# Channel sums of squares in the lead-in: eight TensorE products replaced by running sums on VectorE and GpSimd and two products

## The chip, the cores and the metric

The kernel runs on all 8 cores of one Trainium2 chip. Each core computes 128 of the 1024 tokens from start to end, without exchange between cores. The time is that of the slowest core, in device microseconds.

## The reference

Two layers: an attention layer with three dilated windows, then a convolution layer. Only the first normalisation matters here: the root mean square of every token over its 1024 channels.

```python
def _rmsnorm(x, g):
    xf = x.astype(jnp.float32)
    y = xf * lax.rsqrt(jnp.mean(xf * xf, axis=-1, keepdims=True) + RMS_EPS)
    return (y * g.astype(jnp.float32)).astype(x.dtype)
...
    for i in range(DEPTH):
        h = _rmsnorm(x, pre_norm_g[i])
        ...
        if i % N_MIXERS == 0:
            y = _attention_branch(h, attn_w_in[j], attn_w_out[j], cos, sin)
```

`_attention_branch` projects h to queries, keys and values, turns queries and keys by cos and sin of the positions, and applies the windows.

## The kernel before

Channels lie on partitions, tokens along the free dimension. A core reads the 1024 tokens that its queries can see, as 8 chunks `x[k]` of 128 channels by 1024 tokens. The normalisation is put off: products are made of x times the gain, and the factor 1/rms of a token (`rstd`) is multiplied into the cos and sin tables later. So TensorE may start before the sums of squares exist, but no key can be turned before the tables are scaled.

The lead-in, with five engine programs that run each in its own order and wait on semaphores:

- SyncE starts the loads of x and of the first weights. After the weight Q0 it waits on `s_sum` and then loads weight V1 into a buffer that has served for squares; the masks and later weights are queued behind.
- ScalarE writes for each chunk the high part of x times gain (L870) and, two chunks behind (`LAG`), the square of a chunk (L874) into one of three buffers. Then comes the square root (L878), the sines (L881), the high part of a weight.
- VectorE writes the low part of each chunk (`low_part`, L1127: x times gain less the high part, two inputs in SBUF). Behind the last one comes a chain of 18 small instructions on 256 columns for the angles (`link`, L1136 to L1150), then the reciprocal of the root (L1153) and the product of the sine and cosine tables with it (L1157).
- GpSimd writes the columns of the queries (`keep.hq`, L980, 160 columns a chunk), and later the low parts of weights (L196).
- TensorE (`first_keys`) runs for each chunk six matmuls of 512 columns on the first weight (L148 to L150), six of 336 columns per chunk on the second (`second_group`), and for the squares of each chunk four matmuls with a matrix of ones (`sum_squares`, L631), which add over the partitions into `bank_o`. Each of these appears twice in the trace, as "x8". Behind all of it comes `spread(0)` (L643), which waits for the scaled tables (`s_tab`) and spreads them over the partitions.

All stages after that need the tables: VectorE turns keys and queries with them, and TensorE takes scores, transposes and further projections in a fixed order.

Of the kernel before, what the change touches and what calls it, by code (L numbers as in the profile page):

```python
# [22 lines left out]
ACT = mybir.ActivationFunctionType  # L23
ALU = mybir.AluOpType
# [4 lines left out]
SEQ, DM = 1024, 1024  # L29
KC = DM // P  # L30
# [4 lines left out]
NL = SEQ // RES  # L35
# [84 lines left out]
def wait(eng, sem, value):  # L120

    if value > 0:
        eng.wait_ge(sem, value)
# [110 lines left out]
def attention(nc, a, keep):  # L234
# [26 lines left out]
    with ExitStack() as ctx:  # L261
# [51 lines left out]

        squares = [rstd[:], keep.g.rearrange("p k n -> p (k n)")[:, 0:SEQ], w.raw[V1][:]]
        ANGLES = 2 + 2 * 8
# [14 lines left out]
        s_sq = m.sem("squared")  # L330
        s_sum = m.sem("squares_summed")
        s_std = m.sem("std_done")
        s_rstd = m.sem("rstd_done")
# [114 lines left out]
        with nc.Block() as block:  # L448
            @block.sync
            def _(sp):  # L450
# [9 lines left out]
                for i in (Q2, K0, Q1, V0, Q0):  # L460
                    w.load(sp, i)
                sp.wait_ge(s_sum, KC - 2)
                w.load(sp, V1)
# [17 lines left out]
            def _(pe):  # L481
# [112 lines left out]
                def first_keys():  # L594
# [13 lines left out]
                    for k in range(KC):  # L608
# [7 lines left out]
                        if k == 2:  # L616
                            sum_squares(0)
                            second_group(0)
                            sum_squares(1)
                            second_group(1)  # L620
                        elif k > 2:
                            sum_squares(k - 1)
                    sum_squares(KC - 1)
                    for k in range(2, KC):
                        second_group(k)

                def sum_squares(k):

                    pe.wait_ge(s_sq, k + 1)
                    for r in range(RES):  # L630
                        last = pe.matmul(bank_o[32 * r:32 * r + 32, 0:NL], keep.ones[:, 0:32], squares[k % 3][:, r * NL:(r + 1) * NL],  # L631
                                         start=k == 0, stop=k == KC - 1)
                    last.then_inc(s_sum, 1)
# [175 lines left out]
            def _(act):  # L809
# [55 lines left out]
                for k in range(KC + LAG):  # L865
# [5 lines left out]
                    if k >= LAG:  # L871
                        i = k - LAG
                        wait(act, s_sum, i - 2)
                        act.activation(squares[i % 3], x[i], ACT.Square).then_inc(s_sq, 1)  # L874

                act.wait_ge(s_consts, 16)
                act.wait_ge(s_sum, KC)
                act.activation(rstd_c, bank_o[:, 0:NL], ACT.Sqrt, scale=1.0 / DM, bias=keep.consts[:, 3:4]).then_inc(s_std, 1)  # L878
# [62 lines left out]
            def _(pool):  # L941
# [28 lines left out]
                for e in range(2):  # L970
# [4 lines left out]
                pool.tensor_copy(select.rearrange("p r (g i) -> p r g i", g=4),  # L975
                                 keep.ident.rearrange("p (r i) -> p r i", r=RES).unsqueeze(2).broadcast_to([P, RES, 4, 32])).then_inc(s_const, 1)
                pool.wait_ge(s_gain, 16)
                for k in range(KC):
                    pool.wait_ge(s_x[k], 16)
                    pool.tensor_scalar(keep.hq[:, k, :].rearrange("p (r n) -> p r n", r=RES), cols(x[k], *QUERIES), chan[:, PRE0, k:k + 1],  # L980
                                       None, ALU.mult).then_inc(s_hq, 1)
                pool.wait_ge(w.s_lo, 2)
                w.lo_part(pool, 2)
# [16 lines left out]
            def _(dve):  # L1000
# [122 lines left out]
                def low_part(k):  # L1123
# [3 lines left out]
                    dve.scalar_tensor_tensor(h[1][:, k, :], x[k], gain, f(h[0][:, k, :]), ALU.mult, ALU.subtract).then_inc(s_hlo, 1)  # L1127

                links = [0]
                for k in range(KC):  # L1130
                    low_part(k)
                    if k == 2:
                        w.lo_part(dve, 1)
                dve.wait_ge(s_pos, 16 * RES)
                dve.wait_ge(s_consts, 16)
# [795 lines left out]
```

## Time and profile before

| what | value |
|---|---|
| time, median of 2 runs | 617.69 us (615.66 to 619.72) |
| the profiled execution | 615.66 us, span of its slowest core (core 0) 613.9 us |
| spans of the 8 cores | 609.1 to 613.9 us |
| TensorE busy on core 0 | 594.8 us (97%) |
| VectorE, ScalarE, GpSimd busy on core 0 | 380.1, 267.5, 197.9 us |
| DMA | 84.75 MB, mean 138 GB/s |

The profiled execution is one of the two runs. About 1.8 us lie outside its span. The times of rows below are from the start of the span of core 0, where no other core is named.

### The profile page before, as it was taken

To read this page: it belongs to the slowest core of one execution; us is meant where nothing else is said; L and a number is where in the kernel's file an instruction comes from. 1 tells how busy PE (TensorE), PEld (TensorE's weight loads), DVE (VectorE), ACT (ScalarE), POOL (GpSimd) and SP (SyncE) were. 2 spreads that over 40 slices of the span, in tenths; PEclk is the share of its full clock that TensorE was granted. 3 is DMA by queue.
4 is the path that set the end of the run, shared out by engine and by line. 5 is a ranking of instruction groups with operands and counts; after the bars stand their busy time and mean duration, and the time that the engine had idled before them with its cause. 6 is when DMAs were issued, how large, how long until landed. Compare 5 with 4: busy or idle time off the path is not lost. (4 is left out here: it accounts for less than half of the span.)

```text
span 613.9 us, 12573 instructions; the slowest of 8 cores (609.1 to 613.9 us)
## 1 busy us (share of the span) xinstructions
PE 594.8 (97%) x4786; PEld 555.8 (91%) x4786; DVE 380.1 (62%) x955; ACT 267.5 (44%) x689; POOL 197.9 (32%) x219
## 2 busy tenths in 40 slices
PE   8999999999999999999999999999999899998988
PEld 6599899899899899999999989998889898987887
DVE  4768693694595496396397387454552424999432
ACT  5753244243334325316306306257550434888531
POOL 3328334325326317316325335000000100898010
PEclk9999999999999999999999999999999999999999
DMA  8966018008008107206305404364669946666561
GB/s 243 302 165 177 27 42 232 3 10 238 29 2 236 39 1 204 72 1 186 92 0 156 121 0 139 103 170 141 206 208 276 288 140 203 217 216 209 173 222 35
DMA packets 24876, 84.75 MB, mean 138 GB/s; under 512 B 3056, under 2 KB 4848, under 8 KB 24688
## 3 DMA queue, kind: packets, MB, share of 16 engines
q1 hardware_dynamic: 24816, 83.94, 45.9%
q8 instruction: 39, 0.64, 0.4%
q14 instruction: 21, 0.17, 0.1%
HBM read 83.41 MB, written 0.52 MB: 137 GB/s over the span
## 5 line engine op out<-in xcount | busy, mean ns | idle before, releaser
L148 PE MATMUL all_bank_p<-layer_h_hi,all_w_hi 128*128 128x336 f32 (+2 forms) x488 | 167.4, 343 | 0.9 <-DVE layer_h_lo L1127 0.9
L150 PE MATMUL all_bank_p<-layer_h_hi,all_w_lo 128*128 128x336 f32 (+2 forms) x488 | 161.2, 330 | 0.0
L149 PE MATMUL all_bank_p<-layer_h_lo,all_w_hi 128*128 128x336 f32 (+2 forms) x488 | 161.1, 330 | 0.0
L196 POOL TENSOR_TENSOR all_w_lo<-all_w_raw,all_w_hi 128x1024 fp32r<-128x1024 f32 x38 | 90.5, 2382 | 130.8 <-ACT all_w_hi L190 130.8
L148 PEld LDWEIGHTS all_bank_p<-layer_h_hi,all_w_hi 128*128 128x128 f32 x488 | 91.6, 188 | 10.0 <-issue 4.2
L150 PEld LDWEIGHTS all_bank_p<-layer_h_hi,all_w_lo 128*128 128x128 f32 x488 | 91.6, 188 | 5.7
L149 PEld LDWEIGHTS all_bank_p<-layer_h_lo,all_w_hi 128*128 128x128 f32 x488 | 91.7, 188 | 4.8
L830 ACT ACTIVATE at_x_or_values_and_prob<-at_x_or_values_and_prob,at_bias 128x520 f32<-128x520 f32 x32 | 23.4, 731 | 132.8 <-DVE at_bias L1083 132.8
L1018 DVE TENSOR_TENSOR at_rope_parts_or_mixed<-all_bank_p,all_sin 64x160 f32<-64x160 f32 (+3 forms) x120 | 70.1, 584 | 1.6
L959 POOL TENSOR_TENSOR at_keys<-at_rope_parts_or_mixed 128x512 f32<-128x512 f32 (+1 forms) x32 | 34.7, 1095 | 72.7 <-DVE at_rope_parts_or_mixed L1018 72.7
L1015 DVE TENSOR_TENSOR at_rope_parts_or_mixed<-all_bank_p,all_cos 128x512 f32<-128x512 f32 (+2 forms) x38 | 27.9, 735 | 44.3 <-PE all_bank_p L150 38.6
L520 PE MATMUL all_bank_p<-all_h_queries,all_w_raw 128*128 128x160 f32 x352 | 50.5, 300 | 0.0
L520 PEld LDWEIGHTS all_bank_p<-all_h_queries,all_w_raw 128*128 128x128 f32 x352 | 48.3, 190 | 0.0
L1642 POOL TENSOR_TENSOR ta_acc<-ta_acc,ta_tap 128x128 f32<-128x128 f32 x85 | 35.5, 457 | 37.4 <-ACT ta_tap L1547 37.2
L842 ACT ACTIVATE at_x_or_values_and_prob<-all_bank_t,at_rstd_of_keys 128x80 f32<-128x80 f32 (+1 forms) x128 | 30.8, 322 | 36.2 <-PE all_bank_t L570 35.9
L190 ACT ACTIVATE all_w_hi<-all_w_raw 128x1024 fp32r<-128x1024 f32 x40 | 42.1, 1053 | 3.3 <-DMA all_w_raw<-w 2.8
L1747 DVE SCALAR_TENSOR_TENSOR all_bank_o<-ta_u,all_chan,all_bank_o 128x128 f32<-128x128 f32 x131 | 35.8, 349 | 0.0
L850 ACT ACTIVATE at_deep_prob<-all_bank_t,at_rstd_of_keys 64x20 f32<-64x20 f32 x128 | 34.8, 272 | 1.2
L1631 POOL MEMSET ta_warm<- 128x1 f32 x1 | 0.1, 98 | 96.9 <-POOLq L448 96.9
L1547 ACT ACTIVATE ta_tap<-ta_u,all_chan 128x128 f32<-128x128 f32 x85 | 30.0, 395 | 0.6 <-POOL ta_acc L1642 0.3
L1090 DVE TENSOR_SCALAR at_x_or_values_and_prob<-at_x_or_values_and_prob,at_den 128x456 f32<-128x456 f32 x32 | 27.7, 865 | 1.1
L825 ACT ACTIVATE at_v_turned_in<-at_v_turned_in 128x64 f32<-128x64 f32 x16 | 4.1, 257 | 54.5 <-PE all_bank_p L150 30.4
(270 smaller groups left out, 1080.5 us busy)
## 6 DMA issues: line engine op xcount, KB each, us to landing
all_w_raw<-w SPq DMA_DIRECT2D x136, 512.0 KB, 5.1
all_w_raw<-xt SPq DMA_DIRECT2D x8, 512.0 KB, 4.2
at_x_or_values_and_prob<-xk SPq DMA_DIRECT2D x5, 512.0 KB, 8.2
ta_pp_weights<-pw SPq DMA_DIRECT2D x1, 1024.0 KB, 7.1
all_h_queries<-xq SPq DMA_DIRECT2D x1, 640.0 KB, 10.2
all_cos<-xk SPq DMA_DIRECT2D x1, 512.0 KB, 13.0
all_sin<-xk SPq DMA_DIRECT2D x1, 512.0 KB, 13.5
at_deep_prob<-xk SPq DMA_DIRECT2D x1, 512.0 KB, 14.6
```

Of the source, the lines that this page charges most:

```text
L148: pe.matmul(out, lhs[0], rhs[0], start=first, stop=False)
L149: pe.matmul(out, lhs[0], rhs[1], start=False, stop=False)
L150: return pe.matmul(out, lhs[1], rhs[0], start=False, stop=last)
L190: act.activation(self.hi[n % NW][:], self.raw[SPLIT[n] % NRAW][:], ACT.Copy).then_inc(self.s_hi, 1)
L196: eng.tensor_tensor(self.lo[n % NW][:], self.raw[SPLIT[n] % NRAW][:], f(self.hi[n % NW][:]), ALU.subtract).then_inc(self.s_lo, 1)
L520: last = pe.matmul(out[:, 0:NQ], w.whole(i, k), keep.hq[:, k, :], start=k == 0, stop=k == KC - 1)
L842: act.activation(probT[0:rows, s % 2, i * NROW:(i + 1) * NROW], bank_t[0:rows, at + i * NROW:at + (i + 1) * NROW], ACT.Copy, scale=rcol[0: ...
L850: last = act.activation(to, source, ACT.Copy, scale=rcol[rows, r:r + 1])
L959: pool.tensor_tensor(keys[g][:, to], cos_part, sin_part, ALU.add).then_inc(s_rot, 1)
L1018: last = dve.tensor_tensor(by_sub_residue(sin_part[there, 0:n], c), by_age(src[here, 0:n], c), sin[here], ALU.mult)
L1642: pool.tensor_tensor(sums[n % 2][:], sums[n % 2][:], tap[g % len(tap)][:], ALU.add).then_inc(s_padd, 1)
L1747: dve.scalar_tensor_tensor(dst, src, wk, dst, ALU.mult, ALU.add).then_inc(s_dtap, 1)
```

## The change

Squares of even chunks are added up by VectorE in the buffer of chunk 0, those of odd chunks by GpSimd in the buffer of chunk 1: three additions of 128x1024 each. The squares of chunks 2 to 7 go to two buffers, one for the even and one for the odd, so ScalarE waits for the addition before the last one of the same parity. TensorE adds over the channels only the two sums, behind four of the eight `second_group` steps. SyncE's wait ahead of V1 is now on the even additions.

```diff
-        squares = [rstd[:], keep.g.rearrange("p k n -> p (k n)")[:, 0:SEQ], w.raw[V1][:]]
+        square_sums = [rstd[:], keep.g.rearrange("p k n -> p (k n)")[:, 0:SEQ]]
+        squares = square_sums + [w.raw[V1][:], zsil.rearrange("p k n -> p (k n)")[:, 0:SEQ]]
...
-                sp.wait_ge(s_sum, KC - 2)
+                sp.wait_ge(s_even, KC // 2 - 1)
                 w.load(sp, V1)
...
                         if k == 2:
-                            sum_squares(0)
                             second_group(0)
-                            sum_squares(1)
                             second_group(1)
-                        elif k > 2:
-                            sum_squares(k - 1)
-                    sum_squares(KC - 1)
-                    for k in range(2, KC):
+                    second_group(2)
+                    second_group(3)
+                    sum_squares(0)
+                    sum_squares(1)
+                    for k in range(4, KC):
                         second_group(k)
 
-                def sum_squares(k):
+                def sum_squares(odd):
 
-                    pe.wait_ge(s_sq, k + 1)
+                    pe.wait_ge((s_even, s_odd)[odd], KC // 2 - 1)
                     for r in range(RES):
-                        last = pe.matmul(bank_o[32 * r:32 * r + 32, 0:NL], keep.ones[:, 0:32], squares[k % 3][:, r * NL:(r + 1) * NL],
-                                         start=k == 0, stop=k == KC - 1)
+                        last = pe.matmul(bank_o[32 * r:32 * r + 32, 0:NL], keep.ones[:, 0:32], square_sums[odd][:, r * NL:(r + 1) * NL],
+                                         start=odd == 0, stop=odd == 1)
                     last.then_inc(s_sum, 1)
...
-                        wait(act, s_sum, i - 2)
-                        act.activation(squares[i % 3], x[i], ACT.Square).then_inc(s_sq, 1)
+                        wait(act, (s_even, s_odd)[i % 2], i // 2 - 1)
+                        act.activation(squares[i if i < 2 else 2 + i % 2], x[i], ACT.Square).then_inc(s_sq, 1)
 
                 act.wait_ge(s_consts, 16)
-                act.wait_ge(s_sum, KC)
+                act.wait_ge(s_sum, 2)
...
+                def add_odd_squares(k):
+                    pool.wait_ge(s_sq, k + 1)
+                    wait(pool, s_odd, k // 2 - 1)
+                    pool.tensor_tensor(square_sums[1], square_sums[1], squares[3], ALU.add).then_inc(s_odd, 1)
+
                 pool.wait_ge(s_gain, 16)
                 for k in range(KC):
...
+                    if k % 2 == 1 and k > 3:
+                        add_odd_squares(k - 2)
+                add_odd_squares(KC - 1)
                 pool.wait_ge(w.s_lo, 2)
...
+                def add_even_squares(k):
+                    dve.wait_ge(s_sq, k + 1)
+                    wait(dve, s_even, k // 2 - 1)
+                    dve.tensor_tensor(square_sums[0], square_sums[0], squares[2], ALU.add).then_inc(s_even, 1)
+
                 links = [0]
                 for k in range(KC):
                     low_part(k)
                     if k == 2:
                         w.lo_part(dve, 1)
+                    if k % 2 == 0 and k > 2:
+                        add_even_squares(k - 2)
+                add_even_squares(KC - 2)
```

VectorE, from the low part of chunk 3 to the first instruction of the angle chain, before (`at_rstd`, `all_w_raw` and `at_silu_z` hold squares; `all_cos`, `all_sin` and `at_deep_prob` hold x of chunks 5, 6 and 7):

```order
L1127 SCALAR_TENSOR_TENSOR layer_h_lo<-at_x_or_values_and_prob,all_chan,layer_h_hi 128x1024 [waits at_h_hi_done] x2
L1127 SCALAR_TENSOR_TENSOR layer_h_lo<-all_cos,all_chan,layer_h_hi 128x1024 [waits at_h_hi_done]
L1127 SCALAR_TENSOR_TENSOR layer_h_lo<-all_sin,all_chan,layer_h_hi 128x1024 [waits at_h_hi_done]
L1127 SCALAR_TENSOR_TENSOR layer_h_lo<-at_deep_prob,all_chan,layer_h_hi 128x1024 [waits at_h_hi_done]
L1136 CAST at_rope_parts_or_mixed<-at_rope_parts_or_mixed 128x256 [waits at_constants_in,at_positions_in]
```

and changed:

```order
L1138 SCALAR_TENSOR_TENSOR layer_h_lo<-at_x_or_values_and_prob,all_chan,layer_h_hi 128x1024 [waits at_h_hi_done] x2
L1143 TENSOR_TENSOR at_rstd<-at_rstd,all_w_raw 128x1024 [waits at_squared]
L1138 SCALAR_TENSOR_TENSOR layer_h_lo<-all_cos,all_chan,layer_h_hi 128x1024 [waits at_h_hi_done]
L1138 SCALAR_TENSOR_TENSOR layer_h_lo<-all_sin,all_chan,layer_h_hi 128x1024 [waits at_h_hi_done]
L1143 TENSOR_TENSOR at_rstd<-at_rstd,all_w_raw 128x1024 [waits at_even_squares_added,at_squared]
L1138 SCALAR_TENSOR_TENSOR layer_h_lo<-at_deep_prob,all_chan,layer_h_hi 128x1024 [waits at_h_hi_done]
L1143 TENSOR_TENSOR at_rstd<-at_rstd,all_w_raw 128x1024 [waits at_even_squares_added,at_squared]
L1155 CAST at_rope_parts_or_mixed<-at_rope_parts_or_mixed 128x256 [waits at_constants_in,at_positions_in]
```

An addition stands now behind the low part of chunk 4, of chunk 6 and of chunk 7, so ahead of the low parts of chunks 5 and 7 and of the angle chain.

GpSimd, from the queries of chunk 5 to its first low part of a weight, before:

```order
L980 TENSOR_SCALAR all_h_queries<-all_cos,all_chan 128x160 [waits at_x_in5]
L980 TENSOR_SCALAR all_h_queries<-all_sin,all_chan 128x160 [waits at_x_in6]
L980 TENSOR_SCALAR all_h_queries<-at_deep_prob,all_chan 128x160 [waits at_x_in7]
L196 TENSOR_TENSOR all_w_lo<-all_w_raw,all_w_hi 128x1024 [waits all_w_hi_done,all_w_lo_done]
```

and changed:

```order
L988 TENSOR_SCALAR all_h_queries<-all_cos,all_chan 128x160 [waits at_x_in5]
L983 TENSOR_TENSOR all_gated<-all_gated,at_silu_z 128x1024 [waits at_squared]
L988 TENSOR_SCALAR all_h_queries<-all_sin,all_chan 128x160 [waits at_x_in6]
L988 TENSOR_SCALAR all_h_queries<-at_deep_prob,all_chan 128x160 [waits at_x_in7]
L983 TENSOR_TENSOR all_gated<-all_gated,at_silu_z 128x1024 [waits at_odd_squares_added,at_squared] x2
L196 TENSOR_TENSOR all_w_lo<-all_w_raw,all_w_hi 128x1024 [waits all_w_hi_done,all_w_lo_done]
```

The first addition (chunk 3) stands ahead of the query columns of chunks 6 and 7, the other two (chunks 5 and 7) behind them and ahead of the weight.

TensorE, at the end of the eight chunks of the first weight, before (`all_bank_p` and `all_bank_s` take keys, `all_bank_o` the sums):

```order
L150 MATMUL all_bank_p<-layer_h_hi,all_w_lo 128x512
L631 MATMUL all_bank_o<-at_rstd,all_ones 32x256 x4
L631 MATMUL all_bank_o<-all_gated,all_ones 32x256 x4
L148 MATMUL all_bank_p<-layer_h_hi,all_w_hi 128x336
L149 MATMUL all_bank_p<-layer_h_lo,all_w_hi 128x336
L150 MATMUL all_bank_p<-layer_h_hi,all_w_lo 128x336
L148 MATMUL all_bank_s<-layer_h_hi,all_w_hi 128x336
```

and changed, two steps of the second weight later:

```order
L148 MATMUL all_bank_s<-layer_h_hi,all_w_hi 128x336
L149 MATMUL all_bank_s<-layer_h_lo,all_w_hi 128x336
L150 MATMUL all_bank_s<-layer_h_hi,all_w_lo 128x336
L634 MATMUL all_bank_o<-at_rstd,all_ones 32x256 x4
L634 MATMUL all_bank_o<-all_gated,all_ones 32x256 x4
L148 MATMUL all_bank_p<-layer_h_hi,all_w_hi 128x336
```

All sums over channels stand now at one place, and four steps of the second weight follow them where six did.

## Rows read from the trace of the kernel before

**Rows 1.** The page: busy time of each engine over the span

```profile
PE 594.8 (97%) x4786; PEld 555.8 (91%) x4786; DVE 380.1 (62%) x955; ACT 267.5 (44%) x689; POOL 197.9 (32%) x219
```

**Rows 2.** TensorE in order of time: start, duration (us), engine, line, out<-in, [idle before]

```profile
21.04 0.50 PE L148 MATMUL all_bank_p<-layer_h_hi,all_w_hi 128*128 128x512 f32 x1
22.64 0.64 PE L631 MATMUL all_bank_o<-at_rstd,all_ones 128*32 128x256 f32 x8
23.21 0.50 PE L148 MATMUL all_bank_p<-layer_h_hi,all_w_hi 128*128 128x512 f32 x1
29.59 0.61 PE L631 MATMUL all_bank_o<-all_gated,all_ones 128*32 128x256 f32 x8
30.14 0.42 PE L148 MATMUL all_bank_p<-layer_h_hi,all_w_hi 128*128 128x336 f32 x1
35.77 1.03 PE L643 MATMUL all_bank_t<-at_v_turned_in,at_x_or_values_and_prob 128*128 128x256 f32 x4
```

**Rows 3.** VectorE in order of time, same columns

```profile
13.84 1.23 DVE L196 TENSOR_TENSOR all_w_lo<-all_w_raw,all_w_hi 128x1024 fp32r<-128x1024 f32 x1 [0.61 <-ACT all_w_hi L190]
22.40 1.28 DVE L1127 SCALAR_TENSOR_TENSOR layer_h_lo<-all_sin,all_chan,layer_h_hi 128x1024 fp32r<-128x1024 f32 x1 [0.70 <-ACT layer_h_hi L870]
24.38 1.28 DVE L1127 SCALAR_TENSOR_TENSOR layer_h_lo<-at_deep_prob,all_chan,layer_h_hi 128x1024 fp32r<-128x1024 f32 x1 [0.70 <-ACT layer_h_hi L870]
25.59 0.29 DVE L1136 CAST at_rope_parts_or_mixed<-at_rope_parts_or_mixed 128x256 f32<-128x256 int32 x1
30.91 1.75 DVE L1153 RECIPROCAL at_x_or_values_and_prob<-at_x_or_values_and_prob 128x256 f32<-128x256 f32 x1 [0.49 <-ACT at_x_or_values_and_prob L878]
32.95 0.76 DVE L1157 TENSOR_TENSOR at_v_turned_in<-at_v_turned_in,at_x_or_values_and_prob 128x256 f32<-128x256 f32 x2 [0.28 <-ACT at_v_turned_in L881]
```

**Rows 4.** ScalarE in order of time, same columns

```profile
20.28 1.04 ACT L874 ACTIVATE at_rstd<-at_x_or_values_and_prob 128x1024 f32<-128x1024 f32 x1
22.27 1.04 ACT L874 ACTIVATE all_gated<-at_x_or_values_and_prob 128x1024 f32<-128x1024 f32 x1
30.34 0.47 ACT L878 ACTIVATE at_x_or_values_and_prob<-all_bank_o,all_consts 128x256 f32<-128x256 f32 x1 [3.14 <-PE all_bank_o L631]
```

**Rows 5.** GpSimd in order of time, same columns

```profile
18.25 0.68 POOL L980 TENSOR_SCALAR all_h_queries<-all_cos,all_chan 128x160 f32<-128x160 f32 x1
33.94 2.38 POOL L196 TENSOR_TENSOR all_w_lo<-all_w_raw,all_w_hi 128x1024 fp32r<-128x1024 f32 x1 [11.70 <-ACT all_w_hi L190]
```

**Rows 6.** GpSimd, then VectorE, in order of time, around 74 us

```profile
73.77 1.29 POOL L959 TENSOR_TENSOR at_keys<-at_rope_parts_or_mixed 128x512 f32<-128x512 f32 x1 [3.46 <-DVE at_rope_parts_or_mixed L1018]
...
73.92 1.40 DVE L1090 TENSOR_SCALAR at_x_or_values_and_prob<-at_x_or_values_and_prob,at_den 128x456 f32<-128x456 f32 x1
62.55 0.46 DVE L1090 TENSOR_SCALAR at_x_or_values_and_prob<-at_x_or_values_and_prob,at_den 128x456 f32<-128x456 f32 x1
```

**Rows 7.** GpSimd, then VectorE, in order of time, around 488 us

```profile
487.08 0.52 POOL L1627 TENSOR_TENSOR ta_y<-ta_y,ta_rstd 128x160 f32<-128x160 f32 x1 [6.22 <-DVE ta_rstd L1657]
...
487.03 1.35 DVE L1665 SCALAR_TENSOR_TENSOR ta_y<-ta_y,all_chan,ta_rstd 128x160 f32<-128x160 f32 x2
490.23 0.38 DVE L1665 SCALAR_TENSOR_TENSOR ta_y<-ta_y,all_chan,ta_rstd 128x160 f32<-128x160 f32 x1
```

**Rows 8.** Core 5: GpSimd, then VectorE, in order of time

```profile
14.44 3.03 POOL L980 TENSOR_SCALAR all_h_queries<-at_x_or_values_and_prob,all_chan 128x160 f32<-128x160 f32 x2 [1.51 <-DMA at_x_or_values_and_prob<-xk]
...
15.56 1.35 DVE L1127 SCALAR_TENSOR_TENSOR layer_h_lo<-at_x_or_values_and_prob,all_chan,layer_h_hi 128x1024 fp32r<-128x1024 f32 x1
```

**Rows 9.** TensorE on core 0, in order of time, near the end

```profile
594.56 5.70 PE L1404 MATMUL all_bank_s<-all_h_queries,all_w_raw 128*128 128x128 f32 x32 [1.87 <-DVE all_h_queries L1670]
```

**Rows 10.** Busy time in one window, columns as in its heading: core 0, then core 3

```profile
core 0: us, PE busy (x) PEld busy (x) DVE busy (x) ACT busy (x) POOL busy (x), PEclk, DMA share, GB/s
596.00:600.00 4.00, 4.00 (x24) 4.00 (x23) 0.74 (x4) 0.00 (x0) 0.00 (x0) 0.57 0.00 0
...
596.00:600.00 4.00, 4.00 (x39) 4.00 (x38) 1.66 (x6) 0.78 (x3) 0.00 (x0) 1.00 0.11 33
```

More of the change, by code:

```diff
@@ L331, in attention @@
         s_sum = m.sem("squares_summed")
+        s_even = m.sem("even_squares_added")
+        s_odd = m.sem("odd_squares_added")
         s_std = m.sem("std_done")
```

## Prediction

> **What bounds the kernel now.** I read the page first: TensorE is busy 594.8 of 613.9 us [rows 1], so over the whole span little but TensorE's own work and its few waits can give time back. The change touches only the first 36 us. There I read the five engines in order of time.
>
> TensorE first [rows 2]. From 21.04 to 23.21 us lies one chunk in the old order: six matmuls of 512 columns and the eight rows of the squares, 2.17 us. The squares take from 22.64 to 23.21, 0.57 us, and the first matmul behind them lasts 0.50 and not 0.40, so a chunk's squares cost about 0.6 to 0.75 us of TensorE. The last squares end at about 30.1, the six remaining steps of the second weight start at 30.14 and end at 35.77: 0.94 us a step. At 35.77 `spread(0)` starts and has not waited.
>
> Then what feeds it. VectorE writes the low part of chunk 6 from 22.40 and of chunk 7 from 24.38, each 1.28 us [rows 3]; so chunks arrive 1.98 us apart, and low part 7 is there at 25.66. TensorE is slower than that by 0.19 us a chunk. The angle chain runs from 25.59 to 30.42 (the reciprocal starts at 30.91 after 0.49 idle): 4.83 us. The root [rows 4] starts at 30.34, behind the squares; the reciprocal takes 1.75 us, the table products end at 32.95 + 0.76 = 33.71 [rows 3]. So the scaled tables are ready 2.06 us before TensorE asks for them at 35.77. The time at which `spread(0)` starts is what the rest of the kernel hangs on, since every key waits for the tables, and that is what I follow.
>
> **What is removed.** Six of eight squares' products leave TensorE. If nothing else were late, TensorE would have chunk 7's low part at 25.7, 1.4 us of matmuls, six steps of 0.94 (5.6) and two products (1.3): 34.0 us. So 1.7 us is the most that the removal can bring, as the low parts, not TensorE, then set the pace.
>
> **What is added.** Three additions of 128x1024 on VectorE, each like the subtraction of the same shape, 1.23 us [rows 3], and three on GpSimd, each like its subtraction, 2.38 us [rows 5]. Both have two inputs in SBUF. What the two engines do to each other decides the case. In [rows 6] a GpSimd instruction with SBUF inputs runs from 73.77 to 75.06, and the VectorE instruction that starts at 73.92 takes 1.40 us, where the same one alone takes 0.46. In [rows 7] the VectorE instruction is of the low part's kind, two inputs in SBUF: two of them take 1.35 us from 487.03 beside a GpSimd addition that lasts from 487.08 to 487.60; alone one takes 0.38. So VectorE stands still for the greater part of a GpSimd tensor addition. The other way: on core 5 two writings of query columns take 3.03 us on GpSimd from 14.44 [rows 8], where one alone takes 0.68 [rows 5], since low parts were running; VectorE's low part from 15.56 lasts 1.35 beside them, 0.07 longer. So GpSimd comes in between two VectorE instructions, and a short one holds VectorE hardly at all. I take for a GpSimd addition of 1024 columns 2.2 of its 2.38 us as blocked for VectorE (my estimate: in rows 6, 0.94 of 1.29 us was lost though VectorE came 0.15 late), and that the two take turns.
>
> The same rows bear on a rule. The Trainium skill, "SBUF — State Buffer", section "Who interferes with whom", says that the two engines share a pair of ports as an exclusive lock, which whoever comes first holds for its whole instruction, the other blocking fully. By that rule each of the two short column writings between the low parts would hold VectorE 0.55 to 0.68 us as well, some 1.2 us more than my sum; rows 8 with their 0.07 us speak against that for the short ones, rows 6 and 7 for it in the long ones. It stands below as a rival.
>
> **The walk, step by step** (time before in brackets):
> - VectorE adds chunk 2 at 19.7 to 20.9, then low part 5 to 22.1. TensorE is behind by then: nothing lost.
> - The square of chunk 3 ends at 20.28 + 1.04 = 21.32 [rows 4]. GpSimd is free (columns of chunk 5 end at 18.93 [rows 5]), asks, and gets in when low part 5 has been read, at 22.0: blocks until 24.2.
> - Low part 6 could start at 22.40; it goes on at 24.2 and ends at 25.4 (23.68): 1.7 late.
> - Addition of chunk 4 to 26.6, low part 7 to 27.85 (25.66): 2.2 late. In between GpSimd writes its two columns, until 27.1.
> - GpSimd's addition of chunk 5 blocks from 27.8 to 30.0. VectorE's addition of chunk 6 comes behind: 31.15.
> - The square of chunk 7 needs the buffer that this addition of chunk 5 frees: 30.05 to 31.1. GpSimd adds it from 31.15 to 33.6, and VectorE's angle chain, of which a first 0.3 us has got through, is blocked: its other 4.5 us run from 33.55 to 38.05 (30.42).
> - TensorE has the odd sum at 33.65, is through the products at 34.25 and through four steps (3.76) at 38.0. The root is there at 34.8. It is no longer what is late: the reciprocal is queued behind the chain, from 38.1 to 39.85 (32.66).
> - Table products to 40.7 (33.71). TensorE starts `spread(0)` at 40.7 (35.77).
>
> **The sum:** +4.9 us at `spread(0)`. VectorE is busy without a break from its first turn of keys on and its queue moves as a whole, TensorE's order behind it too, so I let all of it through to the end. SyncE's V1 load goes out at 31.2 and not at about 28, with the masks behind it; neither is wanted before 49 us, so that is free. GpSimd's first weight part, at 33.94 before [rows 5], moves behind the sines, about 5 us, as its reader does.
>
> Against the profiled execution that is 615.66 + 4.9 = 620.6 us; against the median of the two runs 617.69 + 4.9 = 622.6. I name 622.0, nearer to the median, since the profiled execution was the lower of the two.
>
> **Rivals.**
> - *Engines overlap freely* (additions at 1.23 and 2.38 us, nobody blocked). Then GpSimd adds chunk 3 until 23.74, chunk 5 from 25.4 to 27.8; square 7 ends at 28.9, its addition at 31.3; products to 31.95; four steps to 35.7; tables 31.95 + 3.5 = 35.5. Start of `spread(0)` 35.8: 617.7. For it: no row of the lead-in itself shows a long GpSimd instruction beside a low part. Against it: rows 6 and 7. Even here the buffer for square 7 eats the whole gain. 20%.
> - *Faster: TensorE's own work was the limit and its floor is met.* GpSimd's first addition blocks nothing and the odd sum is done by about 29.7, the time at which TensorE reaches it, so `spread(0)` starts at 34.0: 617.7 - 1.7 = 616.0. It decides on whether the three GpSimd additions and the square between the last two fit into 21.4 to 29.7, 8.3 us; they need 3 x 2.38 + 1.04 = 8.2 and the columns of two chunks (1.4). 9%.
> - *Whole-instruction lock.* The column writings hold VectorE too: 4.9 + 1.2, 623.8. 8%.
> - *TensorE's clock falls.* Near the end TensorE stands idle 1.87 us [rows 9], and in the 4 us behind it core 0 shows a granted clock of 0.57, so mostly the lower of its two levels, 1.2 and not 2.4 GHz, where core 3 after the same work has 1.00 [rows 10]: (1.00 - 0.57) x 4 = 1.7 us lost. In my walk TensorE idles about 1.9 us before chunk 6, 1.8 before the odd sum and 2.7 before `spread(0)`. A fall before 38 us costs nothing (there TensorE waits anyway and the loss only fills the last gap); one that reaches beyond 40.7 costs 1.7, two 3.4: 624.3 to 626. 17%.
> - *Slower by over 2%.* The same falls would have to come again in each of the eight head-pair stages because VectorE's lateness opens gaps there: 4.9 + 8 x 1.7 = 18.5, 636 us. It decides on gaps of TensorE of about 1.9 us behind `spread(0)`; rows of before show it busy 97%, so no. 2%.
>
> **How the numbers follow.** The forecast itself gets 44%, with the time between 619 and 624 for an error of 1 us in the turns and the two bases. The range reaches down to the two faster cases and up to the one with two falls: 616.0 to 626.5. Two per cent, 12.4 us, is about what a measurement of this kernel can tell from no change. Only the last rival crosses it upwards, none downwards: faster 1%, same 96%, slower 3%.
>
> **What would show it.** In the profile after: low part 6 lasting about 3 us instead of 1.28; the angle chain starting near 31 and standing still for over 2 us; `spread(0)` at 40 to 41 behind the table products of VectorE and not behind ScalarE's root; TensorE's waits on low parts and on GpSimd's sum adding up to over 5 us. I am wrong if GpSimd's additions and VectorE's low parts both keep their lengths while they overlap, or if `spread(0)` moves and the end does not.

## The result, and where the time went

The changed kernel takes 622.07 us (median of 15 runs), the kernel before 615.57 us (median of 14). The ratio is 1.010, with a 95% interval of 1.0073 to 1.0128: the change costs 6.2 us, between 4.5 and 7.9. Ratios, here and below, are of the executions in which no die of the chip was slowed down, while the medians are of all (one of the 15 took 669 us). On a second chip the unaltered change gave 1.010 again (1.0084 to 1.0115).

The profiled execution of the change has spans of 613.6 to 619.6 us; core 7 is the slowest. The page, against [rows 1]:

```profile
PE 592.4 (96%) x4738; PEld 555.2 (90%) x4738; DVE 391.8 (63%) x958; ACT 268.9 (43%) x689; POOL 208.2 (34%) x222
```

TensorE is busy 2.4 us less (each time on the slowest core) and the kernel became longer. The start of `spread(0)` (L643 before, L646 now) tells nearly all of it. I read it on all eight cores: before 35.3 to 36.6 us, median 35.6; now 40.9 to 44.6 us, median 41.9. That is +6.3 us at this point and +6.2 us at the end, so in the median nothing behind it gives back or adds much. Core by core the two do not go together: core 0 starts `spread(0)` 5.7 us later and its span is 0.2 us longer.

VectorE on core 0 of the change, in order of time (start, duration, engine, line, what), where [rows 3] stood before:

```profile
21.59 3.04 DVE L1138 SCALAR_TENSOR_TENSOR layer_h_lo<-all_sin,all_chan,layer_h_hi 128x1024 fp32r<-128x1024 f32 x1 [0.30 <-ACT layer_h_hi L873]
24.56 1.21 DVE L1143 TENSOR_TENSOR at_rstd<-at_rstd,all_w_raw 128x1024 f32<-128x1024 f32 x1
25.70 1.33 DVE L1138 SCALAR_TENSOR_TENSOR layer_h_lo<-at_deep_prob,all_chan,layer_h_hi 128x1024 fp32r<-128x1024 f32 x1
...
28.09 0.40 DVE L1155 CAST at_rope_parts_or_mixed<-at_rope_parts_or_mixed 128x256 f32<-128x256 int32 x1
...
28.91 2.57 DVE L1158 TENSOR_SCALAR at_rope_parts_or_mixed<-at_rope_parts_or_mixed 128x256 f32<-128x256 f32 x2
...
32.21 2.89 DVE L1165 SCALAR_TENSOR_TENSOR at_v_turned_in<-at_rope_parts_or_mixed 128x256 f32<-128x256 f32 x2
...
37.18 1.74 DVE L1172 RECIPROCAL at_x_or_values_and_prob<-at_x_or_values_and_prob 128x256 f32<-128x256 f32 x1
38.95 0.76 DVE L1176 TENSOR_TENSOR at_v_turned_in<-at_v_turned_in,at_x_or_values_and_prob 128x256 f32<-128x256 f32 x2
```

The low part of chunk 6 (21.59) takes 3.04 us and not 1.28, two small instructions of the angle chain 2.57 us (28.91) and two others 2.89 us (32.21), where such pairs took 0.5 and 0.75 before:

```profile
26.30 0.50 DVE L1139 TENSOR_SCALAR at_rope_parts_or_mixed<-at_rope_parts_or_mixed 128x256 f32<-128x256 f32 x2
...
27.52 0.75 DVE L1146 SCALAR_TENSOR_TENSOR at_v_turned_in<-at_rope_parts_or_mixed 128x256 f32<-128x256 f32 x2
```

These three places are GpSimd's three additions, on core 0 of the change:

```profile
20.61 2.95 POOL L983 TENSOR_TENSOR all_gated<-all_gated,at_silu_z 128x1024 f32<-128x1024 f32 x1
23.53 2.71 POOL L988 TENSOR_SCALAR all_h_queries<-all_sin,all_chan 128x160 f32<-128x160 f32 x1
26.22 2.44 POOL L988 TENSOR_SCALAR all_h_queries<-at_deep_prob,all_chan 128x160 f32<-128x160 f32 x1
28.63 2.50 POOL L983 TENSOR_TENSOR all_gated<-all_gated,at_silu_z 128x1024 f32<-128x1024 f32 x1
32.30 2.52 POOL L983 TENSOR_TENSOR all_gated<-all_gated,at_silu_z 128x1024 f32<-128x1024 f32 x1 [1.17 <-ACT at_silu_z L877]
```

The query columns between them take 2.71 and 2.44 us where one alone takes 0.68 [rows 5]: there it is GpSimd that is held. ScalarE cannot square chunk 7 before the addition of chunk 5 is over:

```profile
31.16 1.06 ACT L877 ACTIVATE at_silu_z<-at_deep_prob 128x1024 f32<-128x1024 f32 x1 [4.30 <-POOL all_gated L983]
```

TensorE stands for 3.66 us in front of the odd sum and then runs slowly. Its rows, where [rows 2] stood before, and two windows with the granted clock in the column ahead of the DMA share:

```profile
30.58 0.64 PE L634 MATMUL all_bank_o<-at_rstd,all_ones 128*32 128x256 f32 x8
34.88 1.08 PE L634 MATMUL all_bank_o<-all_gated,all_ones 128*32 128x256 f32 x8 [3.66 <-POOL all_gated L983]
...
36.33 0.48 PE L149 MATMUL all_bank_p<-layer_h_lo,all_w_hi 128*128 128x336 f32 x1
36.61 0.48 PE L150 MATMUL all_bank_p<-layer_h_hi,all_w_lo 128*128 128x336 f32 x1
...
41.50 1.02 PE L646 MATMUL all_bank_t<-at_v_turned_in,at_x_or_values_and_prob 128*128 128x256 f32 x4
```

```profile
34.00:36.00 2.00, 1.12 (x9) 0.32 (x9) 2.00 (x4) 0.00 (x0) 0.82 (x1) 0.50 1.00 326
36.00:38.00 2.00, 2.00 (x7) 2.00 (x8) 2.00 (x7) 1.89 (x3) 0.00 (x0) 0.50 0.14 55
...
40.00:42.00 2.00, 2.00 (x14) 1.95 (x14) 0.00 (x0) 0.00 (x0) 2.00 (x1) 1.00 0.00 0
```

From the matmul at 36.33 to the next are 0.28 us where it was 0.15 before; the granted clock is 0.50, the lower level of 1.2 GHz. It is 1.00 until 33 us, 0.56 from 33 to 34, within TensorE's wait, and 0.50 from there until nearly 40 us. The four steps from 35.89 to 41.50 take 5.6 us and not 3.8. Over 30 to 44 us all eight cores have a mean granted clock of 0.63 to 0.88; before it was 1.00 on all.

What delays `spread(0)` differs among the cores. On four of them (0, 2, 4, 5) the tables are ready (on core 0 at 39.71) and TensorE's slow steps end last, as above. On cores 3 and 6 GpSimd's last addition takes 5.01 us: it starts inside the angle chain and ends 2.2 us after the chain. VectorE's reciprocal then waits 4.04 us for ScalarE's root, and still TensorE's slow steps end last: on core 3 the tables are ready at 41.89 and `spread(0)` starts at 43.26. Core 3, GpSimd and then VectorE:

```profile
32.24 5.01 POOL L983 TENSOR_TENSOR all_gated<-all_gated,at_silu_z 128x1024 f32<-128x1024 f32 x1 [1.17 <-ACT at_silu_z L877]
...
32.16 0.75 DVE L1165 SCALAR_TENSOR_TENSOR at_v_turned_in<-at_rope_parts_or_mixed 128x256 f32<-128x256 f32 x2
...
34.58 0.48 DVE L1169 TENSOR_SCALAR at_v_turned_in<-at_v_turned_in 128x256 f32<-128x256 f32 x2
```

On cores 1 and 7, and on these alone, TensorE waits for the tables (1.1 us). Their product takes 2.95 us instead of 0.76 [rows 3], beside GpSimd's first low part of a weight. Core 7, VectorE and then GpSimd:

```profile
40.76 2.95 DVE L1176 TENSOR_TENSOR at_v_turned_in<-at_v_turned_in,at_x_or_values_and_prob 128x256 f32<-128x256 f32 x2
...
41.06 2.37 POOL L196 TENSOR_TENSOR all_w_lo<-all_w_raw,all_w_hi 128x1024 fp32r<-128x1024 f32 x1 [4.43 <-ACT all_w_hi L190]
```

### The profile page after: what moved, and what is told of

It reads as the page before. It is cut to its first block and busy times, and to the rows that moved or that the text cites. A ratio compares the mean times of both kernels' runs of the same rounds, so it can differ in the third digit from the quotient of the medians.

```text
span 619.6 us, 12487 instructions; the slowest of 8 cores (613.6 to 619.6 us)
## 1 busy us (share of the span) xinstructions
PE 592.4 (96%) x4738; PEld 555.2 (90%) x4738; DVE 391.8 (63%) x958; ACT 268.9 (43%) x689; POOL 208.2 (34%) x222
```

## Experiments

All times are ratios to the kernel before, run on the same chip. The chips differ by about 1% in absolute time, so whole times are compared only as ratios. "Start" is the start of `spread(0)`, median of the eight cores of the profiled execution, one for each run. The change's two traces, from two chips, differ in it by 1.2 us, so less than that tells nothing by itself.

| run | additions by | start (us) | ratio, 95% interval |
|---|---|---|---|
| before | none | 35.6 | 1 |
| the change | VectorE 3, GpSimd 3 | 41.9 | 1.010, 1.0073 to 1.0128 |
| the change again (e9) | the same | 43.1 | 1.010, 1.0084 to 1.0115 |
| e1 | VectorE 3, even chunks | 34.1 | 0.9983, 0.9967 to 0.9999 |
| e1 again (e11) | the same | 34.5 | 0.9966, 0.9952 to 0.9979 |
| e2 | GpSimd 3, odd chunks | 38.7 | 1.0052, 1.0036 to 1.0068 |
| e3 | VectorE 6 | 39.1 | 1.0094, 1.0056 to 1.0132 |
| e4 | the change and filler matmuls | 42.1 | 1.0090, 1.0061 to 1.0120 |
| e5 | none; 3 idle ones on GpSimd | 38.2 | 1.0032, 0.9993 to 1.0071 |
| e6 | the change, own buffer for square 7 | 42.5 | 1.0113, 1.0050 to 1.0177 |
| e7 | e3, GpSimd's weight part held back | 37.6 | 1.0021, 0.9995 to 1.0048 |
| e8 | e4, GpSimd's weight part held back | 40.6 | unclear |
| e10 | VectorE 2, steps moved into gaps | 34.8 | 0.9992, 0.9964 to 1.0019 |

### One half alone: e1 and e2

e1 leaves out GpSimd's additions; TensorE sums the odd chunks one by one again.

```diff
+                            sum_squares(1)
...
+                        elif k in (4, 6):
+                            sum_squares(k - 1)
...
+                    sum_squares(KC - 1)
                     sum_squares(0)
-                    sum_squares(1)
...
-                    if k % 2 == 1 and k > 3:
-                        add_odd_squares(k - 2)
-                add_odd_squares(KC - 1)
```

> Only VectorE's half of the change: it adds the even squares, GpSimd adds nothing, TensorE sums each odd chunk as before (four odd products and one for the even sum). Theory L (VectorE and GpSimd additions hold each other up): nothing of the loss is left; low part 6 keeps 1.28 us, spread(0) starts on the median core at 34.8 to 35.6 us (35.6 before, 41.9 with the change), time within 1 us of before. Theory W (the additions are simply too much work ahead of the angle chain, and would be without any holding): half of it stays, VectorE's part: chain 1.9 us later, spread(0) at 37.5 to 39, time +2 to +3 us.

Start 34.1 us, below the interval that either theory gave, and the only version whose interval lies below 1. Core 0, VectorE (low part 6, reciprocal, table product), then TensorE:

```profile
21.54 1.28 DVE L1142 SCALAR_TENSOR_TENSOR layer_h_lo<-all_sin,all_chan,layer_h_hi 128x1024 fp32r<-128x1024 f32 x1 [0.30 <-ACT layer_h_hi L876]
...
31.32 1.74 DVE L1176 RECIPROCAL at_x_or_values_and_prob<-at_x_or_values_and_prob 128x256 f32<-128x256 f32 x1
33.10 0.76 DVE L1180 TENSOR_TENSOR at_v_turned_in<-at_v_turned_in,at_x_or_values_and_prob 128x256 f32<-128x256 f32 x2
...
34.00 1.10 PE L649 MATMUL all_bank_t<-at_v_turned_in,at_x_or_values_and_prob 128*128 128x256 f32 x4
```

Low part 6 is 1.28 us again. Three products fewer on TensorE now pay 1.5 us, of the 1.7 that the prediction gave as the most. Theory W, by which the additions' work alone would make this version late, is out.

e2 is the mirror image: VectorE adds nothing, TensorE sums the even chunks.

```diff
+                            sum_squares(0)
...
+                        elif k in (3, 5, 7):
+                            sum_squares(k - 1)
...
-                    sum_squares(0)
...
-                    if k % 2 == 0 and k > 2:
-                        add_even_squares(k - 2)
-                add_even_squares(KC - 2)
```

> Only GpSimd's half: it adds the odd squares, TensorE sums each even chunk as before, VectorE adds nothing. Theory L: the greater part of the loss stays, since low parts 6 and 7 and the angle chain are still held by GpSimd's additions of 2.2 us each: low part 6 about 3 us, GpSimd's last addition ends between 33 and 37, spread(0) at 39 to 43 us, time +4 to +7 us. Theory W: GpSimd adds 3 x 2.38 us beside VectorE, the odd sum is ready at about 31.3, spread(0) at 36, time +0.5 us or less.

Start 38.7 us, a ratio of 1.0052: below the 39 that theory L had as its lower end, and far from W's 36; the time, +0.52% or 3.2 us, is also a little below L's 4 to 7. On three cores GpSimd's last addition takes 4.8 us. On core 0 low part 6, which would take 1.28 us, is held although VectorE has no additional work at all:

```profile
21.75 2.66 DVE L1144 SCALAR_TENSOR_TENSOR layer_h_lo<-all_sin,all_chan,layer_h_hi 128x1024 fp32r<-128x1024 f32 x1 [0.71 <-ACT layer_h_hi L875]
...
20.75 2.57 POOL L989 TENSOR_TENSOR all_gated<-all_gated,at_silu_z 128x1024 f32<-128x1024 f32 x1 [1.23 <-ACT at_silu_z L883]
```

e1 gains 1.5 us, e2 loses 3.1, and both together lose 6.3: VectorE's additions are worth having alone and cost 3.2 us more where GpSimd's are there too.

### The price of holding by itself: e5

The kernel before, with three additions of a scratch buffer on GpSimd that no other engine waits for.

```diff
+                    if k > 4:
+                        pool.tensor_tensor(idle, idle, idle, ALU.add).then_inc(s_idle, 1)
+                        pool.wait_ge(s_idle, k - 3)
```

> The kernel before with three more GpSimd instructions: additions of 128x1024 in a scratch buffer that nobody reads or waits for, behind the query columns of chunks 5, 6 and 7. No other engine gets work or a wait. Theory L (holding): each holds VectorE by about 2.2 us, low parts of 1.28 us become 3 to 3.5 us, low part 7 ends 2 to 5 us later, spread(0) at 37.5 to 40.5 us on the median core where it was 35.6, time +2 to +5 us. Theory W: nothing waits for them, spread(0) 35.6 us, time unchanged.

Start 38.2 us, 2.6 later than before, at a ratio of 1.0032 whose interval just reaches 1, so the loss is shown at the start and not in the time. Core 0, VectorE and then GpSimd:

```profile
19.64 2.79 DVE L1134 SCALAR_TENSOR_TENSOR layer_h_lo<-all_cos,all_chan,layer_h_hi 128x1024 fp32r<-128x1024 f32 x1 [0.70 <-ACT layer_h_hi L871]
22.35 1.42 DVE L1134 SCALAR_TENSOR_TENSOR layer_h_lo<-all_sin,all_chan,layer_h_hi 128x1024 fp32r<-128x1024 f32 x1
23.69 2.91 DVE L1134 SCALAR_TENSOR_TENSOR layer_h_lo<-at_deep_prob,all_chan,layer_h_hi 128x1024 fp32r<-128x1024 f32 x1
...
27.23 2.19 DVE L1146 TENSOR_SCALAR at_rope_parts_or_mixed<-at_rope_parts_or_mixed 128x256 f32<-128x256 f32 x2
...
34.75 2.92 DVE L1164 TENSOR_TENSOR at_v_turned_in<-at_v_turned_in,at_x_or_values_and_prob 128x256 f32<-128x256 f32 x2
...
19.45 1.89 POOL L987 TENSOR_TENSOR at_silu_z<-at_silu_z 128x1024 f32<-128x1024 f32 x1
...
22.95 2.57 POOL L987 TENSOR_TENSOR at_silu_z<-at_silu_z 128x1024 f32<-128x1024 f32 x1
...
27.33 1.94 POOL L987 TENSOR_TENSOR at_silu_z<-at_silu_z 128x1024 f32<-128x1024 f32 x1
...
34.92 2.46 POOL L196 TENSOR_TENSOR all_w_lo<-all_w_raw,all_w_hi 128x1024 fp32r<-128x1024 f32 x1 [5.66 <-ACT all_w_hi L190]
```

Two low parts take 2.79 and 2.91 us, a pair of the chain 2.19. Neither VectorE, ScalarE nor TensorE has more work or a further wait, so this is the holding alone, and it is shown. There is a fourth place that I had not put there: the table product takes 2.92 us, since the later tables meet GpSimd's weight part at 34.92.

### The other collision: e3 and e7

e3 has all six additions on VectorE.

```diff
-                    if k % 2 == 1 and k > 3:
-                        add_odd_squares(k - 2)
-                add_odd_squares(KC - 1)
...
-                    if k % 2 == 0 and k > 2:
-                        add_even_squares(k - 2)
-                add_even_squares(KC - 2)
+                    if k > 3:
+                        add_squares(k - 2)
+                add_squares(KC - 2)
+                add_squares(KC - 1)
```

> All six additions on VectorE, none on GpSimd; two sums, two products on TensorE as in the change. Theory L: VectorE has 3.7 us more work than in the change, but nobody holds it: low parts stay 1.28 us, chain ends at about 35.4, spread(0) at 37.5 to 38.5 us, so 3.5 to 4 us less than with the change and 2 to 3 us more than before. Theory W: more work on VectorE than in the change makes it later than the change: spread(0) at 42 us or more.

Start 39.1 us: less than the change, as theory L said, but 1 us later than its range, and the time, 1.0094, is no better than the change's. The ratio is larger than 3.5 us at the start explain (0.6%). More is lost behind the start: from there to the end of its span the median core takes 582.8 us, where e1, e2 and e4 on the same chip have 579.2 to 579.7. TensorE had waited 4.4 to 4.5 us for the tables on every core, and from 40 to 44 us the mean granted clock of the eight cores is 0.59, against 1.00, 0.99 and 0.95 in those runs. By these figures I estimate 1.7 us of the loss as the clock's, (1.00 - 0.59) x 4; the rest stays open. Core 0, VectorE's table product and GpSimd:

```profile
36.87 2.90 DVE L1175 TENSOR_TENSOR at_v_turned_in<-at_v_turned_in,at_x_or_values_and_prob 128x256 f32<-128x256 f32 x2
...
37.02 2.47 POOL L196 TENSOR_TENSOR all_w_lo<-all_w_raw,all_w_hi 128x1024 fp32r<-128x1024 f32 x1 [13.21 <-ACT all_w_hi L190]
```

ScalarE has the sines 1.3 us before the reciprocal is done, goes on to the high part of the weight, and GpSimd starts its low part 0.15 us behind VectorE's first table product. e7 holds this part back until the tables are scaled:

```diff
                 pool.wait_ge(w.s_lo, 2)
+                pool.wait_ge(s_tab, 1)
                 w.lo_part(pool, 2)
```

> All six additions on VectorE as in the run e3, and GpSimd's first low part of a weight waits until the tables are scaled. In e3 it started at 37.0 and the table product beside it took 2.90 us instead of 0.76. If that collision is the whole gap: table product 0.76 us again, tables ready at 37.6, spread(0) at 37.0 to 37.8 us (39.1 in e3), time 2 us less than e3. Rival: the product waits for the sines; spread(0) stays at 39.

Start 37.6 us, 1.5 us less than e3's. e3 and e7 ran on different chips, each beside the kernel before on its own: the ratio falls from 1.0094 to 1.0021. The table product on core 0:

```profile
36.77 0.76 DVE L1176 TENSOR_TENSOR at_v_turned_in<-at_v_turned_in,at_x_or_values_and_prob 128x256 f32<-128x256 f32 x2
```

On core 0 no instruction of VectorE's lead-in is held here, and yet the start is 2.0 us later than before: e1's three additions fit into the room that the tables had, and three more cost their full length (37.6 against 34.1, 3.5 us for three of 1.2). So work counts once that room is used up; it is not all of the change's loss.

### TensorE's clock: e4 and e8

e4 puts 16 matmuls of ones into TensorE's wait for the odd sum. They compute nothing that is used.

```diff
                     sum_squares(0)
+                    for i in range(NFILL):
+                        pe.matmul(bank_t[:, 0:P], keep.ones[:], keep.ones[:], start=True, stop=True)
                     sum_squares(1)
```

> The change with 16 matmuls of ones by ones (128 columns, about 0.22 us each) on TensorE between the two products of the sums, where it waits 3.7 to 6.1 us for GpSimd. They compute nothing that is used. Theory C (a fall of TensorE's clock behind that wait costs part of the loss): the four steps of the second weight behind the odd sum take 3.8 us instead of 5.6, spread(0) 1 to 2 us earlier on the cores whose additions end early (median 40 to 41), time 1 to 1.5 us less than with the change. Rival: the tables are what is late, spread(0) starts no earlier, no difference.

The clock did what was expected, the start did not. Core 0, TensorE, then the granted clock in two windows:

```profile
31.19 3.84 PE L628 MATMUL all_bank_t<-all_ones 128*128 128x128 f32 x32
34.96 0.64 PE L637 MATMUL all_bank_o<-all_gated,all_ones 128*32 128x256 f32 x8
...
36.09 0.32 PE L148 MATMUL all_bank_s<-layer_h_hi,all_w_hi 128*128 128x336 f32 x1
36.25 0.32 PE L149 MATMUL all_bank_s<-layer_h_lo,all_w_hi 128*128 128x336 f32 x1
...
42.09 1.10 PE L649 MATMUL all_bank_t<-at_v_turned_in,at_x_or_values_and_prob 128*128 128x256 f32 x4 [2.62 <-DVE at_v_turned_in L1179]
```

```profile
36.00:38.00 2.00, 2.00 (x15) 2.00 (x14) 2.00 (x7) 1.97 (x4) 0.00 (x0) 1.00 0.36 146
38.00:40.00 2.00, 1.47 (x10) 1.20 (x8) 1.97 (x3) 1.19 (x2) 0.67 (x1) 1.00 0.00 0
```

The clock stays at 1.00, matmuls are 0.15 us apart, the four steps end at 39.5 and not 41.5. But `spread(0)` starts at 42.09, behind a table product that takes 2.94 us on this core beside GpSimd's weight part. Cores 0, 2 and 7 have this collision, cores 1 and 3 an addition of 5.01 us. On the three with neither the start is 39.6 to 40.8 us, where the change has 40.9 to 41.8 on its four. By these the clock costs some 1 us where nothing else is late, no more than two traces differ by; in the median another delay came up in its place. e8 adds the line of e7 to e4:

> The run e4 (filler matmuls at the odd sum's wait) and the same guard on GpSimd's first low part. If clock and collision both cost and each hid the other: no core has a table product over 0.8 us, spread(0) follows the last product of the sums or the reciprocal: 39.5 to 40 us on cores whose last addition takes 2.5 us, 42 on those with 5.0, median about 40.2 (41.9 with the change, 42.1 in e4). Rival (TensorE's own steps are what is late): no change against e4.

Start 40.6 us, seven cores between 39.8 and 41.1 and one, with a last addition of 5.01 us, at 43.0. So clock and collision together are worth 1.3 to 2.5 us of the start (against 41.9 and 43.1), and in e4 the collision hid what the clock gave. The guard alone was not run in the change. The time itself is unclear: four runs lie between 619.9 and 640.3 us.

### The buffer of square 7: e6

```diff
-                        wait(act, (s_even, s_odd)[i % 2], i // 2 - 1)
+                        if i < KC - 1:
+                            wait(act, (s_even, s_odd)[i % 2], i // 2 - 1)
```

Square 7 is written to a free stretch of `rope`, and the last addition reads it there.

> The change, but the square of chunk 7 has a buffer of its own, so ScalarE need not wait until GpSimd has added chunk 5. If the buffer wait carries the loss: square 7 ends at about 27.9 and not 32.2, GpSimd's last addition starts at 31.1 and not 32.3, odd sum 1.2 us earlier, spread(0) near 40.6 (41.9 with the change). If turns between the engines carry it: GpSimd asks 1.2 us earlier but into the same run of VectorE instructions, and is let in early on some cores and only behind the angle chain on others; median of spread(0) 40.5 to 42, no measurable gain in time.

Start 42.5 us: no gain. The last addition starts 3.2 us after the cast began on every core (on core 0 at 32.55 for a cast at 29.36), where core 0 of the change shows 4.2 (32.30 for 28.09), and takes 2.4 us on every core. So the odd sum is there earlier by that count, but now it holds the chain right behind the addition before it, and the table product is held on all eight cores. Core 0, VectorE:

```profile
30.19 2.57 DVE L1160 TENSOR_SCALAR at_rope_parts_or_mixed<-at_rope_parts_or_mixed 128x256 f32<-128x256 f32 x2
32.68 2.63 DVE L1162 TENSOR_SCALAR at_rope_parts_or_mixed<-at_rope_parts_or_mixed 128x256 f32<-128x256 f32 x2
...
40.22 2.90 DVE L1178 TENSOR_TENSOR at_v_turned_in<-at_v_turned_in,at_x_or_values_and_prob 128x256 f32<-128x256 f32 x2
```

The wait for the buffer sets when the hold falls, not how long VectorE stands: the reciprocal starts 9.09 us after the cast began, here (38.45 for 29.36) and in the change (37.18 for 28.09). What the earlier odd sum gives TensorE is hidden by the held product. With 0.76 for 2.90 us there I estimate a start near 40.3; no run has this buffer together with the guard of e7.

### The change again, and a version that beats both

> The change itself, unaltered, beside the next two on one chip. Ratio to before 1.007 to 1.013 as on the first chip; spread(0) on the median core between 41 and 43 us.

Start 43.1 us, ratio as before. Four cores have the 5.01 us addition this time, where it was two: which engine gets in is not the same from run to run.

> The kernel of e1 once more (only VectorE's additions of the even squares, TensorE sums the odd ones), to see whether its 0.2% against before holds. If its 1.5 us at spread(0) arrive at the end: ratio 0.997 to 0.999 to before, and about 1.2% below the change on the same chip. Rival: the gain is taken back in the tail, ratio 1.000.

Ratio 0.9966, below 1 in both measurements; by that ratio 2.1 us less than before, and 8.5 us less than the change on that chip (613.77 against 622.27). The prediction's 1.7 us would be 0.3%. e1 is the version to keep.

e10 tried to get more out of it (the lines differ from those of e1):

```diff
-                        elif k in (4, 6):
+                        elif k in (3, 4):
+                            second_group(k - 1)
+                        if k in (4, 6):
                             sum_squares(k - 1)
-                    second_group(2)
-                    second_group(3)
-                    sum_squares(KC - 1)
-                    sum_squares(0)
+                    for i in (KC - 2, KC - 1, 0):
+                        sum_squares(i)
...
-                add_even_squares(KC - 2)
```

> As e1, but VectorE adds only chunks 2 and 4 (chunk 6 is a product of TensorE, so the angle chain starts 1.2 us earlier), and two of the second weight's steps run behind chunks 3 and 4, where TensorE waits for low parts. Worked out from e1's rows: last product of the sums at 29.7, tables at 33.2, TensorE there at 33.4: spread(0) 33.2 to 33.8 us (34.1 in e1, 35.6 before), ratio to before 0.996 to 0.998. Rival: the waits for low parts are too short to hold the steps, spread(0) 34.1 or later.

Start 34.8 us, ratio 0.9992: the rival, no better than e1. On core 0 the last product of the sums ends at 31.2 us and not 29.7, and the root waits for it; TensorE shows no more wait from 17.7 us on. There was less room between the chunks than I had taken, and the sixth product is one more on its path.

## Why the prediction was right, and where it wasn't

**The bound and the place.** Right in the median. `spread(0)` is the point on which the end hangs: +6.3 us there, +6.2 at the end; in e5 +2.6 there and 0.3% (2.0 us, with an interval from -0.4 to 4.4) at the end. e3 lost more behind it (+3.5 there, 0.94% at the end).

**VectorE and GpSimd hold each other.** Right, and now shown by e5. The terms: low part 6 was to end 1.7 us late by a hold of 2.2 us and took 3.04 us, 1.76 more than 1.28; a pair of the chain lost 2.1 us.

**The turns.** This step failed. "I take (...) that the two take turns": they don't. On cores 0 and 3 GpSimd's query columns waited through two VectorE instructions each, 2.7 and 2.4 us, so the addition of chunk 5 started at 28.63 and not 27.8, the addition of chunk 6 on VectorE was not held, and two of the three holds, not one, fell into the chain. Low part 7 was there at 27.03, 0.8 us earlier than in the walk, and the odd sum at 34.85, 1.2 later. On two cores of eight, and four when repeated, the last addition lost its turn for the whole rest of the chain, 5.01 us; there the root was late and the reciprocal waited for it, which the walk had ruled out ("It is no longer what is late").

**The table product.** This one failed too: "GpSimd's first weight part (...) moves behind the sines, about 5 us, as its reader does" cost it at nothing. I had looked only at its reader, not at whom it holds: 2.2 us of VectorE on cores 1 and 7, of which TensorE stands 1.1, and with e7 against e3 1.5 us of the start.

**The clock.** In the prediction it was a rival with 17%, and a fall before 38 us was to cost nothing, because TensorE would wait for the tables anyway. It fell on all eight cores, in or behind a wait of 3.6 to 6.1 us where I had 1.8, and on six cores the slow steps were the last thing to end: 5.6 us for 3.8. So what was to be seen, `spread(0)` at 40 to 41 behind VectorE's table products, came on two cores only. On core 0 those products ended at 39.71, 1.0 us before the walk's 40.7, and it was TensorE that started at 41.50. The fall was counted among the rivals and its price of 1.7 us fits; its place did not.

**The whole-instruction lock.** Low part 6 lost 1.76 us and two pairs of the chain 2.1 each beside additions of about 2.4 us. These held times agree with the exclusive lock of the Trainium skill ("SBUF — State Buffer", "Who interferes with whom"). The rival that took it for the short instructions as well did not come about: low part 7 took 1.33 us beside a query column, 0.05 more than alone, the cast 0.40 instead of 0.29, where whole instructions would have been 0.55 to 0.68 each.

**The sum.** +4.9 us was said, +6.2 measured (4.5 to 7.9); at `spread(0)` 4.9 against 6.3, and 7.5 in the repeat. That 622.0 lies so near to 622.07 is partly chance: the sum was 1.3 us short, and the base on which 622.0 rests (617.1, between the two that I had) was 1.5 us above the median of 14 runs. The sum itself has errors that cancel: VectorE's path came out 1.0 us too long on core 0, and TensorE's clock, the late root and the table product were left out. The most that the removal could bring, 1.7 us, held in e1 (1.5 and 1.1).

## What to carry to other kernels

Work moved to GpSimd is not priced by its own duration: ask what VectorE instructions will stand beside it (held here were ones with two SBUF inputs and, in the angle chain, 256-column ones with one), and give each such meeting most of the length of the GpSimd addition (here 1.8 to 2.2 us of 2.4). When a step is delayed, look also for what its delay brings it next to; here an unchanged instruction of GpSimd met an unchanged product of VectorE. And test a two-engine change by halves: here one half was a gain.

## What was not expected of the hardware

- GpSimd, once it waits, is let in ahead of some VectorE instructions and not ahead of others. On core 0 of the change it got in ahead of low part 7 and of the cast (1.33 and 0.40 us), but not between low part 6 and the addition behind it, nor between low part 7 and its addition. Inside the chain it got in after 0.1 us on six cores and only at the chain's end, 2.6 us later, on two. In e6, where it asked earlier in the chain, its last addition took 2.4 us on all eight. What decides is open.
- On core 0 of the change the granted clock fell within a wait of 3.66 us of TensorE (31.2 to 34.88): 1.00 until 33 us, 0.56 from 33 to 34, then 0.50 until nearly 40. Four shorter waits (0.32, 0.75, 1.71 and 0.76 us) lay between 18.7 and 27.2 us. On cores 1, 4 and 7, after waits of the same 3.65 us, it was still 1.00 at 35 us and fell only behind the wait. With matmuls of ones in that wait it stayed at 1.00 on five cores through 30 to 44 us and was between 0.88 and 0.98 on the other three.
